# Six late tiles of the second gate's weights in three pairs, instead of four in two

### What is the reference?

```python
mod = cond @ w_ada[l] + b_ada[l]                    # six vectors of 2048; the last is gate2
shift1, scale1, gate1, shift2, scale2, gate2 = jnp.split(mod, N_MOD, axis=-1)
...
h2 = modulate(rms_norm(x, norm2_g[l]), shift2, scale2)
x = x + gate2[:, None, :] * peer_ffn(h2, w_query[l], sub_keys[l], expert_down[l], expert_up[l])

# peer_ffn: scores choose 16 of 16384 experts in each of 8 heads, then
u = expert_down[ib]
a = jnp.einsum('td,thkd->thk', hb, u)               # the dots
act = jax.nn.gelu(a, approximate=False) * gb
out = jnp.einsum('thk,thkd->td', act, expert_up[ib])
```

### Which lines change?

The stream's part that goes through the ring ends at tile 188 instead of 190 (`IN_PAIRS`), and with it the places of the ring that the gathers take move on by one pair (`LEFT`). The last six tiles come late, in three pairs, issued at 34, 40 and 46 dots and used after up rows 35, 41 and 47.

```diff
-LATE_AT = [34, 42]
-LATE_AFTER = [35, 43]
+LATE_AT = [34, 40, 46]
+LATE_AFTER = [35, 41, 47]
 LATE = 2 * len(LATE_AT)
 IN_PAIRS = N_TILES - LATE
 LEFT = [n % RING for n in range(IN_PAIRS - RING, IN_PAIRS)]
```

### What did one profiled run look like?

The page is one execution under the profiler, slowest core; times in us unless marked ns, Lnnn a source line. Parts: engine busy times, 40 slices in busy tenths (PEclk is TensorE's granted clock), DMA queues, the critical chain, the costliest instruction groups (busy, mean ns, idle before and its releaser), DMA issues.

```text
span 829.6 us, 5770 instructions; the slowest of 8 cores (821.2 to 829.6 us)
## 1 busy us (share of the span) xinstructions
PE 573.5 (69%) x2328; PEld 196.3 (24%) x2328; DVE 230.7 (28%) x409; ACT 62.2 (7%) x155; POOL 126.9 (15%) x132
## 2 busy tenths in 40 slices
PE   2867677897867667766666676678735866479567
PEld 0312242343421122221121222222201222123122
DVE  1000010120000000000010000126798666868765
ACT  0200010021000000010000000101010101011010
POOL 0000000000000000000000000001346665656511
PEclk9899999999899999999999999998876878889779
DMA  9999999999999999999999999999999999989994
GB/s 264 348 344 339 348 343 343 338 344 343 342 341 341 341 346 345 351 351 343 346 338 335 348 347 348 345 350 342 341 327 336 336 332 328 332 282 313 334 360 145
DMA packets 33450, 276.23 MB, mean 333 GB/s; under 512 B 11779, under 2 KB 12035, under 8 KB 12299
## 3 DMA queue, kind: packets, MB, share of 16 engines
q1 hardware_dynamic: 14992, 207.63, 72.7%
q0 software_dynamic: 18432, 68.24, 24.4%
HBM read 341.32 MB, written 0.52 MB: 412 GB/s over the span
## 4 chain that ended last, share of the span: by engine, by line
DMA 73%; PE 15%; issue 5%; POOL 3%; DVE 3%; another core or an unknown queue 1%; SPq 0%; ACT 0%; POOLq 0%; DVEq 0%
DMA slot_pair<-stream 55%; DMA slot_pair<-up,up_rows 14%; PE bank L410 7%; PE bank L671 4%; DMA home_last<-down,expert 4%; PE bank L485 3%; POOL slot_pair L387 1%; POOL slot_pair L373 1%; POOL home_xr L373 0%; POOL home_mod L373 0%; DVE products_b L1071 0%; POOL home_xn L373 0%; SPq L330 0%; PE h_rows L507 0%
## 5 line engine op out<-in xcount | busy, mean ns | idle before, releaser
L410 PE MATMUL bank<-slot_pair,cond_rep 128*64 128x512 f32 x736 | 192.4, 669 | 100.7 <-DMA slot_pair<-stream 100.7
L671 PE MATMUL bank<-slot_pair,diag 128*64 128x512 f32 x480 | 131.2, 708 | 73.1 <-DMA slot_pair<-up,up_rows 55.6
L410 PE MATMUL bank<-slot_pair,h_t 128*64 128x512 f32 x448 | 111.5, 646 | 38.0 <-DMA slot_pair<-stream 36.7
L410 PEld LDWEIGHTS bank<-slot_pair,cond_rep 128*64 128x64 f32 x736 | 55.0, 151 | 230.4 <-issue 121.0
L373 POOL DMA_INDIRECT home_xr<-down,expert x6 | 6.1, 1013 | 582.8 <-DVE expert L1044 571.8
L671 PEld LDWEIGHTS bank<-slot_pair,diag 128*64 128x64 f32 x480 | 44.1, 162 | 159.9 <-issue 156.1
L387 POOL DMA_INDIRECT slot_pair<-up,up_rows x64 | 63.2, 988 | 82.5 <-PE bank L671 54.4
L410 PEld LDWEIGHTS bank<-slot_pair,h_t 128*64 128x64 f32 x448 | 33.4, 147 | 111.3 <-issue 67.1
L853 DVE TENSOR_TENSOR small<-h_rows,vec 128x8 f32<-128x8 f32 x8 | 1.0, 165 | 166.9 <-PE h_rows L429 166.9
L410 PE MATMUL bank<-slot_pair,m_t 128*64 128x512 f32 x128 | 32.5, 654 | 15.6 <-DMA slot_pair<-stream 15.6
L1071 DVE CUSTOM_DVE_ANT_0 products_a<-slot_pair,h_rows 128x2048 bf16<-128x2048 f32 x11 | 25.2, 2287 | 17.7 <-DMA slot_pair<-down,expert 11.2
(11 more groups left out here) (181 smaller groups left out, 364.0 us busy)
## 6 DMA issues: line engine op xcount, KB each, us to landing
slot_pair<-stream SPq DMA_DIRECT2D x95, 2048.0 KB, 32.6
late_pair<-stream SPq DMA_DIRECT2D x2, 2048.0 KB
xr<-x_rows SPq DMA_DIRECT2D x1, 1024.0 KB, 14.5
pool_wt<-pool_w SPq DMA_DIRECT2D x1, 1024.0 KB, 35.1
keys<-keys_t SPq DMA_DIRECT2D x1, 1024.0 KB, 35.7
slot_pair<-up,up_rows POOLq DMA_INDIRECT x64
vec<-vec_in SPq DMA_DIRECT2D x1, 488.5 KB, 4.8
slot_pair<-down,expert POOLq DMA_INDIRECT x22
```

The source lines that it names most:

```text
L410: mm = pe.matmul(bank[b][h * T:(h + 1) * T, :], lhs(cc), w[:, c, h, :], start=(cc == 0 and not opened), stop=(cc == 2 * count - 1))
L671: mm = pe.matmul(bank[g][h * T:(h + 1) * T, :], lhs, rows[:, h * BANK:(h + 1) * BANK], start=first, stop=last)
```

### How long did it take before?

| | |
|---|---|
| time, median of 3 runs | 831.89 us (831.25 to 833.98) |
| profiled execution: its own time | 831.38 us |
| profiled execution: span of the slowest core (core 1) | 829.6 us |
| spans of the 8 cores | 821.2 to 829.6 us |
| busy PE / VectorE / GpSimd / ScalarE | 573.5 / 230.7 / 126.9 / 62.2 us |
| moved by the core's DMA | 276.23 MB, mean 333 GB/s |
| chain that ended last | DMA 73%, PE 15%, issue 5%, GpSimd 3%, VectorE 3% |

### What was expected?

From about 573 us the kernel's end was taken as bounded by the core's own transfers. Two thirds of about 3 us idle DMA at 740 to 750 us counted as won: 831.9 - 2 = 829.9 us, range 824.0 to 836.0 us.

### Faster or slower?

Change in run time: +0.51%.

| | before | after |
|---|---|---|
| time, median of 9 runs each in one comparison | 832.82 us (831.25 to 835.36) | 837.03 us (835.32 to 838.52) |
| ratio, with its 95% interval | | 1.0051 (1.004 to 1.0062), which is 3.3 to 5.2 us, about 4.2 us |
| spans of the 8 cores, profiled execution | 821.2 to 829.6 us | 823.0 to 833.5 us |
| moved by the profiled core's DMA | 276.23 MB | 275.18 MB |
| DMA share from 600 to 620 us, mean (range) of the 8 cores | 0.964 (0.94 to 0.99) | 0.780 (0.75 to 0.85) |

Both kernels load the same bytes; the count by DMA packets, the row above that says 276.23 and 275.18 MB, differs a little from one profile to the next.

What follows compares the result with a forecast made beforehand.

Steps and rivals of the forecast that it cites:

- The step that failed: Ahead of the first gathers: one pair (2.1 MB, about 6.3 us) leaves the stream, putting dots and up rows some 6 us ahead.
- unless it fills or opens a gap: From about 573 us: a transfer only moved costs and gains nothing, except where it fills or opens a DMA gap.
- The gain that was counted: 740 to 750 us: second late pair, issued near 740 us, fills idle DMA of about 3 us; two thirds counted as won.
- TensorE can carry the third pair: Late end: a pair takes TensorE 3.65 us, and it idled 4.42 and 6.82 us waiting for transfers, so no time is added.
- The way to the other side: Late end: single buffer chains pairs, third lands late, TensorE holds up slots 5 us or so: 836 us; slower by over 0.3%: 0.27.

### Why was the prediction wrong?

829.9 us was predicted, in a range of 824.0 to 836.0 us, with faster as the likeliest outcome. The kernel took 837.03 us, 0.5% more than before.

**The main cause of the slowdown.** The pair of weight tiles (2.1 MB) that was taken out of the stream had filled the DMA between 600 and 620 us, where the gathers cannot: the places for down rows are all asked for by 595 us, and the first up row can be issued only at 611.8 us, after four dots, a gelu and the choice of rows. Without the pair the mean DMA share of the eight cores fell there from 0.964 to 0.780, which is 0.184 x 20 = 3.7 us of transfer time lost (the hole, below), and the pair still has to be loaded later. With the changed kernel's first late pair issued after the first dot, near 603 us, and the other two and TensorE's use of all three kept, the share was 0.970 and the kernel stood at 1.0004 of the time before instead of 1.0051. With one pair not loaded at all, and the two late pairs of the kernel before, 6.3 us of transfers less brought only 1.7 us (0.9979).

**The step that failed.** The prediction said that with a pair less ahead of them "dots and up rows should run some 6 us ahead" until it is paid back. At dot 34 they were 3.2 us ahead on the mean of the cores (0.6 to 5.0), and 2.1 us when the profiles of four more kernels that do the same up to there are taken in. The first dot was not ahead at all (599.35 us against 599.60 on the mean of the cores), and the first group's up rows were chosen on core 1 at 611.0 us against 611.2. The pair was taken out behind the tile that releases the first dot (tile 186; the pair is 188 and 189), and from there on the first groups go at the pace of VectorE and GpSimd: four dots and their choice of rows take 9.9 us, eight gathers 10.1 us to issue. The prediction held that the stretch from 600 to 620 us is bounded by transfers, from a DMA share of 0.99 with TensorE busy for 8.57 of 20 us. The same row showed VectorE busy for 18.50 of 20 us, and that was passed over. Both were nearly full at once: the DMA only because the stream had bytes left, VectorE because the dots go one behind the other, 2.28 us each. The bytes taken from a stretch with two full engines left the second one here as the limit, and opened a hole in the first. That a moved transfer costs nothing "unless it fills or opens a gap" was the right rule; the gap that it opens was never looked for. An estimate from these numbers: 2.1 us ahead against 6.3 us of transfers still to come leaves 4.2 us lost, and 3.1 us by the 3.2 of the one pair of profiles; 4.2 us were measured. That the first comes out exact is luck, as single profiles scatter by more than 1 us.

**The gain that was counted.** About 2 of the 3 us of idle DMA at 740 to 750 us were to be won, with the second late pair issued near 740 us. On core 1 TensorE used the first pair only at 744.17 to 747.8 us, and the single buffer let the second go out only then. The DMA shares of the two halves of that gap were 0.59 and 0.81 instead of 0.63 and 0.78. Over 740 to 760 us and all cores the mean share rose from 0.896 to 0.928, 0.6 us.

**TensorE can carry the third pair.** In time this held, in its reason only in part. The prediction said that "neither the earlier work saved nor the later work added lies on the path". TensorE did wait for late pairs, 8.4 us in all on core 1 and 4.2 us on the mean of the cores, and on three of the eight cores the chain that ended last runs through the second pair. But with the hole filled it waited as long (10.8 us on core 1, 3.7 us on the mean), the chain ran through the second pair on three cores again, and the kernel lost nothing that can be measured (1.0004, 0.9991 to 1.0017). Why such a wait costs nothing was not shown.

**The way to the other side.** The prediction's path to 836 us was the chain of pairs through one buffer. The time came out near it, for another reason. Two pairs six dots apart instead of eight, with nothing taken out of the stream, cost nothing that can be measured (0.9997, 0.9983 to 1.0012). Three pairs at eight dots, with ScalarE's copy of the gate moved out of the way and TensorE no longer waiting for a pair, cost the same as at six (1.0051).

What stays open: filling the hole gave back about 3.9 of 4.2 us, and the remainder is inside the intervals. Whether some of it belongs to the late end was not told apart.

### What carries over to other kernels?

Before a transfer is taken out of a stretch with a full DMA, look at what else could be issued there: list the gathers or loads that come next and the wait that releases each; if none can go out, the stretch will empty. Look also at what stands in the queue ahead of the transfer: work that waits for an earlier one does not start sooner. A DMA share near 1 beside another engine near 1 (here VectorE at 18.5 of 20 us) means that the transfer's removal may gain little at that place: here 1.7 us for 6.3 us of transfers. And when a late piece of work moves later, check the program order of every engine that waits for it: with three late pairs eight dots apart, ScalarE's copy of the gate stood 31.46 us for the last pair ahead of an unrelated gelu, and that cost 5 us (1.0108 of the time before against 1.0051 when the copy was moved behind the last group).

### What did the runs show of the hardware?

A late pair of 2.1 MB landed in a median of 14.0 us on the profiled core after (13.0 to 14.1), 150 GB/s, while gathers of the other queue were pending. The three pairs took 22.0% of the 16 DMA engines' time between 700 and 780 us, 5.9 us each, so a pair had some 0.42 of the engines while it was under way (an estimate from these rows), a little under half.

```profile
late_pair<-stream SPq DMA_DIRECT2D x3, 2048.0 KB, 14.0
```

The queues of the same core from 700 to 780 us (packets, MB, share of the 16 engines' time; q1 has the late pairs, q0 the gathers):

```profile
q0 software_dynamic: 5887, 19.27, 71.9%
q1 hardware_dynamic: 432, 6.29, 22.0%
```

The Trainium skill, DMA: Bandwidth & Descriptors, section "Queues, rings and completion order", says that each DMA engine goes round robin between the queues that it has work for, packet by packet. The share of 0.42 fits that, but no run here tells it from another rule, as the sizes of the two queues' packets differ. It was not expected that the late landing mattered so little: with the hole filled, TensorE's waits of 4 to 7 us for such a pair on core 1 did not make the kernel longer.
